# Router stage of a hybrid encoder step: tile norm one tile behind its projection, integer slot arithmetic, residual stored early and added to

## The chip, the cores and the metric

The kernel runs on one NeuronCore of a Trainium2 chip. The metric is the device time of one execution in microseconds (us), the median of several executions. PE is TensorE (matmuls and transposes), DVE is VectorE, ACT is ScalarE, POOL is GpSimd and SP is SyncE, which here only issues DMAs. DMAs that POOL issues run through the software queue, those of SP through the hardware queue; all of them share 16 DMA engines.

## The reference, cut to what matters

One layer is computed for 640 tokens of 1024 features: 512 of a prompt and 8 x 16 of samples. Two attention branches are merged and projected, the residual is added, and a mixture of 16 experts follows, of which each token takes two.

```python
x = x + g1 * mix                                            # mix = merged @ w_out
h = rms_norm(x, p["norm2_g"]) * (1 + sc2) + sh2
x = x + g2 * grouped_moe(h, ...)

affinity = softmax(hf @ w_router)
biased = affinity + b_router
group_score = top_k(biased.reshape(-1, 4, 4), 2)[0].sum(-1)  # 4 groups of 4 experts
best_group = argmax(group_score)
top_idx = top_k(where(in_group, biased, -inf), 2)[1]
top_w = affinity[top_idx] / sum(affinity[top_idx])
y = sum over e of gates[:, e] * ((silu(hf @ w_gate[e]) * (hf @ w_up[e])) @ w_down[e])
```

## The kernel before, in words

Each engine has an instruction stream of its own, written by hand, with semaphores between them. The tokens lie in NT = 5 tiles of 128; a tile's numbers are spread over the 128 partitions by token.

**Out projection and norm.** For each tile t PE computes two halves of 512 columns (`("wo", t, n)`, line 1976, 8 matmuls each). DVE's `residual(t)` multiplies each half by the gate g1 (line 1358) and adds it into `x1[:, t, :]` (line 1362). ACT squares and sums the tile and takes the square root (lines 1019 and 1021). DVE's `second_norm(t)` takes the reciprocal and makes `h2[t % 2]` with one multiply and one add on 1024 columns (lines 1374 and 1375). PE's `turn_h2(t)` transposes it in two groups of four (line 1540, a helper), ACT copies the groups out of PSUM as `h2T` (line 1028), and PE's `router_logits(t)` multiplies by the router's weights (line 1968, 8 matmuls of 16 columns, 16 records). DVE's `logit_rows(t)` copies the logits (line 1379). PE's order is: tile t's projection, the transposes of t-2, the logits of t-3. ACT's order is: square and square root of t, copies of t-2. POOL stores each h2 tile to memory (`h2_rows`), from where the experts gather rows. Meanwhile POOL loads the x rows and SP loads the first expert weights: three parts of expert 0 and one of expert 1 ahead of the projection, three more when it is done (`wo_done`), one more at `e_in`, one at `slots_ready`.

**Router.** All five tiles are then worked on together by short DVE instructions of 80 elements for each partition: softmax (`Exp` on ACT, line 1034, behind `e_in`), the bias `brb` (line 1400; it waits for `y_st`, the bias's DMA), the group and the two experts. `sel_ready` releases PE, which counts for each expert the tokens ahead of each token (`pre`, lines 1990 and 1993) and in all (`cnt`, line 1998). Meanwhile DVE computes the two weights of each token (lines 1436 to 1441). Then come the number of units of 64 rows of each expert, their running sum by four doubling steps of two instructions (lines 1452 to 1456), each entry's slot number, its unit (`found`, lines 1472 and 1473), its place in the unit (line 1474), and one-hot tables `in_job` (36 units, times the token and times the weight) and `at_pos` (128 places). `entries_ready` releases PE's ten f32 matmuls (line 2003, 20 records), which turn them into a table of unit by row: token, weight, and whether it is taken. DVE makes row numbers from it (lines 1484 to 1489) and raises `slots_ready`.

**Experts.** POOL gathers the rows of a unit with an indirect DMA (line 748), PE transposes them, and 28 units run one after the other: gate and up (line 2021), down (line 2032), with ACT and DVE between. POOL adds each unit's result into `expert_rows` in memory with an indirect adding DMA (line 765). Expert weights are loaded three experts ahead.

**End.** SP loads the five tiles of `expert_rows` (line 671). DVE multiplies each by g2 and adds `x1` (lines 1519 and 1520), and SP stores it to the output (line 674).

Of the kernel before, what the change touches and what calls it, by code (L numbers as in the profile page):

```python
# [27 lines left out]
I32 = mybir.dt.int32  # L28
# [50 lines left out]
NCF = 5 * 128 + 16 + 16 + 2 * UNITS + 2 * NT + 4  # L79
# [9 lines left out]
def host_constants():  # L89
# [17 lines left out]
    cf[:, c:c + 2 * NT] = 2 * token  # L107
    c += 2 * NT
# [28 lines left out]
def build(nc, a, o, scratch):  # L137

    ctx = ExitStack()
    with ctx:  # L140
# [49 lines left out]
        entry_token = view(at, 2 * NT)  # L190
        job_end, spare_row = view(at + 2 * NT, UNITS), view(at + 2 * NT + UNITS, 1)
        iota_p = view(at + 2 * NT + UNITS + 1, P)
        row_half = view(at + 2 * NT + UNITS + 1 + P, 1)
# [105 lines left out]
        entry_job, entry_pos = view(rt + 70, 10), view(rt + 250, 10)  # L299
        at_pos = view(O_TMP, 10 * P, "p (c q) -> p c q", q=P)  # L300
        in_job = view(O_TMP + 7168, 10 * 3 * UNITS, "p (c a j) -> p c a j", a=3, j=UNITS)
        dest = view(O_TMP + 1280, UNITS)
        cnt = view(rt + 80, 16); nt = view(rt + 96, 16)
        ends = [view(rt + 128 + 16 * i, 16) for i in range(2)]; base = view(rt + 160, 16)
        brb = view(rt + 274, 16)
# [195 lines left out]
        plan("slots", 1)  # L501
        marks["e"] = list(used)
# [23 lines left out]
        def read(key, ins):  # L526
# [29 lines left out]
                            "e_out sel_ready jobs_ready slots_ready wo_done".split())  # L556
        gx_ld = [sem(f"gate_half_loaded{g}") for g in range(2)]
# [59 lines left out]
        def _(sp):  # L617
# [44 lines left out]
            sp.wait_ge(h2_st[1], 32)  # L662
            expert_part(2, 2)
# [11 lines left out]
            sp.wait_ge(out_st, 16 * NT)  # L675
# [3 lines left out]
        def _(pool):  # L679
# [52 lines left out]
            pool.wait_ge(h2_ready, NT)  # L732
            spread(pool, g2, 5120, 1024, g2_ld)

            pool.dma_start(brb, a["b_router"].unsqueeze(0).broadcast_to([P, NE])).then_inc(y_st, 16)
# [33 lines left out]
            pool.sem_inc(y_all, 1)  # L769
            pool.wait_ge(rows_st, 160)  # L770
# [7 lines left out]
        def _(act):  # L778
# [237 lines left out]
            for t in range(NT + 2):  # L1016
# [5 lines left out]
                if t >= 2:  # L1022
                    u = t - 2
# [8 lines left out]

            act.wait_ge(e_in, 1)
            s.activation(R3["aff"], R3["lg"], ACT.Exp).then_inc(e_out, 100)

# [23 lines left out]
        def _(dve):  # L1059
# [305 lines left out]
            def second_norm(t):  # L1365
# [8 lines left out]
                step(v.scalar_tensor_tensor(h2[t % 2], x1[:, t, :], rstd2[:, t:t + 1], m[:, 1024:2048], ALU.mult, ALU.mult))  # L1374
                v.tensor_tensor(h2[t % 2], h2[t % 2], m[:, 0:1024], ALU.add).then_inc(h2_ready, 1)
# [59 lines left out]
            for i, oh in enumerate((oh1, oh2)):  # L1435
                step(v.tensor_tensor(t2, aff, oh, ALU.mult))
                step(v.tensor_reduce(aw[i], t2, X, ALU.add))
            step(v.tensor_tensor(den, aw[0], aw[1], ALU.add))
            step(v.reciprocal(rden, den))
            for i in range(2):  # L1440
                own(v.tensor_tensor(ew[:, :, i], aw[i], rden, ALU.mult))
# [34 lines left out]
            own(v.tensor_tensor(in_job[:, :, 0, :], in_job[:, :, 2, :], bcast(entry_token, wide, 2), ALU.mult))  # L1476
            own(v.tensor_tensor(in_job[:, :, 1, :], in_job[:, :, 2, :], bcast(ew.rearrange("p t i -> p (t i)"), wide, 2), ALU.mult))
            own(v.tensor_tensor(at_pos, bcast(iota_p, [P, 2 * NT, P], 1), bcast(entry_pos, [P, 2 * NT, P], 2), ALU.is_equal))
# [5 lines left out]
            own(v.tensor_copy(unit_w[:, 0:UNITS], r[:, 1, :]))  # L1484
# [611 lines left out]
```

## Time and profile before

| | us |
|---|---|
| median of 3 runs | 1232.77 (1230.63 to 1234.36) |
| the profiled execution, its own time | 1231.44 |
| its span, first to last instruction | 1229.6 |
| PE busy | 1082.2 (88%) |
| DVE busy | 389.3 (32%) |
| ACT busy | 240.1 (20%) |
| mean granted clock of PE | 0.949 |

Times in the profile count from the start of the span. A line such as L1976 is a line of the kernel before. The chain of waits is followed back from the last instruction: at each step to what released it. The granted clock is 1.00 for 2.4 GHz and 0.50 for 1.2 GHz. Matmul records overlap, so a step is timed from start to start. The share of DMA is the mean busy share of the 16 engines in the stretch.

### The profile page before, as it was taken

What the parts mean: (1) busy time and instruction counts of PE and PEld (TensorE: products, weight loads), DVE (VectorE), ACT (ScalarE), POOL (GpSimd) and SP (SyncE); (2) the same over time, 40 slices, a digit from 0 to 9 for tenths busy, and PEclk for the clock granted to TensorE, in tenths of its full rate; (3) what the DMA queues carried; (4) which work ended last, traced back from release to release, by engine and by line L of the source; (5) the groups of instructions that cost most, each with busy time, mean ns of one, the idle gap of its engine ahead of it and who ended that gap; (6) DMA issues with size and microseconds to landing.
All of it is one profiled execution on the core that took longest, in us unless ns stands there. A gap on an engine that the chain in (4) does not pass through costs nothing.

```text
span 1229.6 us, 21481 instructions
## 1 busy us (share of the span) xinstructions
PE 1082.2 (88%) x8615; PEld 726.7 (59%) x8615; DVE 389.3 (32%) x889; ACT 240.1 (20%) x480; POOL 143.7 (12%) x217
## 2 busy tenths in 40 slices
PE   5899999978878968899999999971999999999991
PEld 4445764456545745567767754561777676767670
DVE  2100839946667744300001002335111111111114
ACT  4111241135555324300000001120101010110100
POOL 0000200110000000200000010010222222222220
PEclk9899999999989979989999999965999999999996
DMA  9543763362010016890030028074597896999935
GB/s 344 200 146 121 263 226 119 114 203 92 1 69 1 7 66 246 246 288 8 1 137 1 1 74 304 35 252 167 154 327 256 261 381 202 327 375 382 373 105 188
DMA packets 103029, 217.03 MB, mean 177 GB/s; under 512 B 9477, under 2 KB 17749, under 8 KB 102694
## 3 DMA queue, kind: packets, MB, share of 16 engines
q1 hardware_dynamic: 91446, 184.41, 42.1%
q0 software_dynamic: 11504, 31.52, 9.4%
q8 instruction: 55, 0.90, 0.3%
q14 instruction: 24, 0.20, 0.1%
HBM read 196.86 MB, written 19.05 MB: 176 GB/s over the span
## 4 chain that ended last, share of the span: by engine, by line
PE 77%; DVE 7%; ACT 5%; DMA 5%; issue 4%; POOL 1%; SPq 0%; DVEq 0%; ACTq 0%; POOLq 0%
PE ps L2021 17%; PE ps L1928 10%; PE ps L1596 9%; PE ps L2032 8%; PE ps L1976 6%; PE ps L1939 6%; PE ps L1622 3%; PE ps L1641 3%; PE ps L1570 2%; PE ps L1540 2%; DMA mem<-in_w_branch_b 2%; PE ps L1723 2%; PE ps L2026 1%; ACT mem L926 1%; PE ps L1896 1%
## 5 line engine op out<-in xcount | busy, mean ns | idle before, releaser
L2021 PEld LDWEIGHTS ps<-mem 128*64 128x64 f32 x3584 | 198.3, 138 | 25.7 <-issue 22.3
L2021 PE MATMUL ps<-mem 128*64 128x128 f32 x3584 | 209.5, 275 | 2.9 <-issue 1.0
L1928 PE MATMUL ps<-mem 128*128 128x320 f32 x512 | 139.2, 432 | 1.1 <-DVEq L1311 1.1
L1928 PEld LDWEIGHTS ps<-mem 128*128 128x128 f32 x512 | 97.2, 190 | 41.7 <-issue 1.3
L1596 PE MATMUL ps<-mem 128*128 128x512 f32 (+1 forms) x320 | 113.3, 514 | 1.8 <-ACT mem L886 0.9
L2032 PE MATMUL ps<-mem 128*64 128x512 f32 x448 | 107.1, 597 | 4.6 <-DVE mem L1511 2.5
L1540 PE MATMUL ps<-mem 128*128 128x128 f32 x432 | 63.9, 291 | 32.7 <-DMA mem<-h_rows,mem 9.6
L1596 PEld LDWEIGHTS ps<-mem 128*128 128x128 f32 x320 | 54.1, 190 | 58.6 <-issue 58.6
L1347 DVE TENSOR_TENSOR mem<-mem,ps 128x320 f32<-128x320 f32 x32 | 15.6, 489 | 198.9 <-PE ps L1939 198.9
L1540 PEld LDWEIGHTS ps<-mem 128*128 128x128 f32 x432 | 53.2, 151 | 42.0 <-issue 17.4
L1939 PE MATMUL ps<-mem 128*128 128x320 f32 x256 | 73.5, 446 | 3.1 <-DMA mem<-in_w_branch_b 2.9
L1509 DVE TENSOR_TENSOR mem<-mem,ps 128x128 f32<-128x128 f32 x56 | 16.2, 289 | 188.2 <-PE ps L2021 188.2
L1976 PE MATMUL ps<-mem 128*128 128x512 f32 x160 | 71.0, 605 | 2.1 <-POOL mem L723 2.1
L1939 PEld LDWEIGHTS ps<-mem 128*128 128x128 f32 x256 | 50.2, 197 | 25.3 <-DMA mem<-in_w_branch_b 3.5
L1053 ACT ACTIVATE mem<-ps,mem 128x512 f32<-128x512 f32 x28 | 19.3, 688 | 185.9 <-PE ps L2032 185.9
L2032 PEld LDWEIGHTS ps<-mem 128*64 128x64 f32 x448 | 31.1, 136 | 40.8 <-issue 40.8
L1976 PEld LDWEIGHTS ps<-mem 128*128 128x128 f32 x160 | 30.8, 194 | 40.5 <-issue 40.5
L1010 ACT ACTIVATE mem<-ps 128x320 f32<-128x320 f32 x32 | 14.0, 438 | 191.9 <-PE ps L1928 191.9
L765 POOL DMA_INDIRECT expert_rows<-mem x28 | 44.8, 1602 | 23.3 <-POOL mem L763 23.3
L1511 DVE COPY mem<-ps 128x128 f32<-128x128 f32 x56 | 16.4, 292 | 95.7 <-PE ps L2026 95.7
L1174 DVE MAX8 mem<-mem 128x8 f32<-128x644 f32 (+3 forms) x65 | 40.9, 630 | 2.0
L1622 PE MATMUL ps<-mem 128*128 128x512 f32 x80 | 37.8, 632 | 3.4 <-DVE mem L1109 3.4
(282 smaller groups left out, 1168.8 us busy)
## 6 DMA issues: line engine op xcount, KB each, us to landing
mem<-in_w_exp_gate SPq DMA_DIRECT2D x16, 2048.0 KB, 12.6
mem<-in_w_exp_up SPq DMA_DIRECT2D x16, 2048.0 KB, 18.1
mem<-in_w_exp_down SPq DMA_DIRECT2D x16, 2048.0 KB, 22.4
mem<-in_w_ada SPq DMA_DIRECT2D x12, 2048.0 KB, 13.9
mem<-in_w_in SPq DMA_DIRECT2D x9, 2048.0 KB, 13.3
mem<-in_cache_b_k SPq DMA_DIRECT2D x8, 1024.0 KB, 5.5
mem<-in_cache_b_v SPq DMA_DIRECT2D x8, 1024.0 KB, 7.8
mem<-in_w_out SPq DMA_DIRECT2D x2, 2048.0 KB, 11.8
```

Of the source, the lines that this page charges most:

```text
L765: pool.indirect_dma_start(y_halves, bass.IndirectOffsetOnAxis(ap=idx_out, axis=0), yj, None, compute_op=ALU.add).then_inc(y_st, 16)
L1174: step(v.max(top8, sc))
L1540: last = tr(dst[:, P * k:P * k + P], b, ident)
L1570: last = mm(b[32 * j:32 * j + 32, 0:P], w, x_, start=(k == 0), stop=(k == KD), skip_group_check=True)
L1596: last = mm(b[:, 0:w], hT[:, k, P * t:P * t + P], slab_k[n][:, k, 0:w], start=(k == 0), stop=(k == KD - 1))
L1622: last = mm(b, hT[:, k, P * t:P * t + P], slab_k[n_qa][:, k, :], start=(k == 0), stop=(k == KD - 1))
L1641: last = mm(b[:, 0:320], slab_k[n][:, k, P * m:P * m + P], hT[:, k, 320 * h:320 * h + 320], start=(k == 0), stop=(k == KD - 1))
L1928: last = mm(b[:, 0:320], w[:, k, P * (m % 4):P * (m % 4) + P], hT[:, k, 320 * h:320 * h + 320], start=(k == 0), stop=(k == KD - 1))
L1939: last = mm(b[:, 0:320], slab_4[slab_no[s_] % NSLAB][:, k, P * m:P * m + P], rows_of[:, k, 320 * h:320 * h + 320], start=(k == 0), stop=(k ...
L1976: last = mm(b, mergedT[:, k, P * t:P * t + P], slab_k[sn][:, k, :], start=(k == 0), stop=(k == KD - 1))
L2021: last = mm(b[UNIT * h:UNIT * h + UNIT, 0:P], x_, w[:, k, 256 * h + P * c:256 * h + P * c + P], start=(k == 0), stop=(k == KD - 1), skip_g ...
L2032: last = mm(bank(7)[UNIT * n:UNIT * n + UNIT, :], hidT[c][:, UNIT * h:UNIT * h + UNIT], w[:, 2 * h + c, 512 * n:512 * n + 512], start=(c = ...
```

## The change

- **Norm.** `second_norm(t)` works on two halves of 512 columns and raises `h2_ready` for each; DVE runs it right behind `residual(t)`. PE has `turn_h2(t-1)` between the two halves of tile t's projection and `router_logits(t-1)` behind them; ACT copies `h2T` of t-1 behind the square root of t.
- **Softmax.** ACT loads the table for Exp explicitly ahead of its wait for `e_in`. The bias is loaded by POOL ahead of the router's weights, into memory that is free by then.
- **Slot table.** The running sum is one scan instruction. Unit and place of an entry come from its integer slot number by a shift and a mask. `in_job` holds whole numbers in bf16: the token in two parts (128 x (token // 64) and 2 x (token % 64)) and the mark; `at_pos_b` is bf16. PE's ten slot matmuls are bf16; DVE adds the two token parts.
- **Weights.** The weights of the tokens are computed behind `slots_ready`, and go through ten further f32 matmuls of 36 columns (`slot_w`), for which ACT copies `at_pos_b` to f32. SP issues the weight part behind `slots_ready` only when the first gather has landed and the weights are there.
- **End.** In the norm's loop POOL stores `x1` to the outputs behind each h2 tile. At the end DVE only multiplies by g2, and POOL adds the product to the output in memory with an adding DMA; SP issues the loads as before and no stores.

The diff, cut to its core:

```diff
-            for t in range(NT):
-                sp.wait_ge(e_out, 100 + t + 1)
-                sp.dma_start(out_rows("y", t), ysum[t]).then_inc(out_st, 16)
...
+            sp.wait_ge(hx_ld, 16)
+            sp.wait_ge(unit_w_ready, 1)
             expert_part(2, 2)
...
+            pool.dma_start(brb, a["b_router"].unsqueeze(0).broadcast_to([P, NE])).then_inc(y_st, 16)
             pool.dma_start(wr, a["w_router"].rearrange("(k p) n -> p k n", k=KD)).then_inc(wr_ld, 16)
             for t in range(NT):
-                pool.wait_ge(h2_ready, t + 1)
+                pool.wait_ge(h2_ready, 2 * t + 2)
                 pool.dma_start(h2d[P * t:P * t + P, :], h2[t % 2]).then_inc(h2_st[t % 2], 16)
+                pool.dma_start(out_rows("y", t), x1[:, t, :]).then_inc(x1_st, 16)
...
+            pool.wait_ge(x1_st, 16 * NT)
+            for t in range(NT):
+                pool.wait_ge(e_out, 100 + t + 1)
+                pool.dma_start(out_rows("y", t), ysum[t], accum_op=ALU.add).then_inc(out_st, 16)
...
-            for t in range(NT + 2):
+            for t in range(NT + 1):
                 if t < NT:
                     act.wait_ge(x1_ready, t + 1)
...
-                if t >= 2:
-                    u = t - 2
+                if t >= 1:
+                    u = t - 1
...
+            load_exp_and_ln()
             act.wait_ge(e_in, 1)
             s.activation(R3["aff"], R3["lg"], ACT.Exp).then_inc(e_out, 100)
+            act.wait_ge(entries_ready, 1)
+            s.activation(at_pos, at_pos_b, ACT.Copy).then_inc(at_pos_ready, 1)
+            act.wait_ge(unit_w_ready, 1)
...
-                step(v.scalar_tensor_tensor(h2[t % 2], x1[:, t, :], rstd2[:, t:t + 1], m[:, 1024:2048], ALU.mult, ALU.mult))
-                v.tensor_tensor(h2[t % 2], h2[t % 2], m[:, 0:1024], ALU.add).then_inc(h2_ready, 1)
+                for n in range(2):
+                    c = slice(512 * n, 512 * n + 512)
+                    step(v.scalar_tensor_tensor(h2[t % 2][:, c], x1[:, t, c], rstd2[:, t:t + 1], m[:, 1024 + 512 * n:1536 + 512 * n],
+                                                ALU.mult, ALU.mult))
+                    v.tensor_tensor(h2[t % 2][:, c], h2[t % 2][:, c], m[:, c], ALU.add).then_inc(h2_ready, 1)
...
-            for t in range(NT + 3):
+            for t in range(NT + 1):
                 if t < NT:
                     residual(t)
-                if 1 <= t <= NT:
-                    second_norm(t - 1)
-                if t >= 3:
-                    logit_rows(t - 3)
+                    second_norm(t)
+                if t >= 1:
+                    logit_rows(t - 1)
...
-            step(v.tensor_copy(ends[0], njobs))
-            for k, d in enumerate((1, 2, 4, 8)):
-                src, dst = ends[k % 2], ends[(k + 1) % 2]
-                own(v.tensor_copy(dst[:, 0:d], src[:, 0:d]))
-                own(v.tensor_tensor(dst[:, d:NE], src[:, d:NE], src[:, 0:NE - d], ALU.add))
-                own.settle()
+            step(v.tensor_tensor_scan(ends[0], njobs, njobs, 0.0, ALU.add, ALU.max))
...
-            step(v.tensor_tensor(found, bcast(job_end, wide, 1), bcast(entries, wide, 2), ALU.is_le))
-            step(v.tensor_reduce(entry_job, found, X, ALU.add))
-            own(v.scalar_tensor_tensor(entry_pos, entry_job, -float(UNIT), entries, ALU.mult, ALU.add))
+            step(v.tensor_copy(entry_slot, entries))
+            own(v.tensor_scalar(entry_job, entry_slot, UNIT.bit_length() - 1, None, ALU.logical_shift_right))
+            step(v.tensor_scalar(entry_pos, entry_slot, UNIT - 1, None, ALU.bitwise_and))
...
-            own(v.tensor_copy(unit_w[:, 0:UNITS], r[:, 1, :]))
-            own(v.tensor_scalar(ids[:, 0:UNITS, 0], r[:, 0, :], row_half, None, ALU.add))
+            step(v.tensor_copy(slot_token, r[:, 0, :]))
+            step(v.tensor_tensor(slot_token, slot_token, r[:, 1, :], ALU.add))
+            own(v.tensor_scalar(ids[:, 0:UNITS, 0], slot_token, row_half, None, ALU.add))
...
-                step(v.tensor_tensor(c, c, g2[t == SMP], ALU.mult))
-                v.tensor_tensor(c, c, x1[:, t, :], ALU.add).then_inc(e_out, 1)
+                v.tensor_tensor(c, c, g2[t == SMP], ALU.mult).then_inc(e_out, 1)
...
-            for t in range(NT + 3):
-                if t < NT:
-                    for n_, sn in enumerate((n0, n1)):
+            for t in range(NT + 1):
+                for n_, sn in enumerate((n0, n1)):
+                    if t < NT:
                         b = may_fill(("wo", t, n_))
...
-                if 2 <= t < NT + 2:
-                    turn_h2(t - 2)
+                    if n_ == 0 and t >= 1:
+                        turn_h2(t - 1)
...
-                    router_logits(t - 3)
+                    router_logits(t - 1)
...
+            pe.wait_ge(weights_ready, 1)
+            pe.wait_ge(at_pos_ready, 1)
+            b = may_fill("slot_w")
+            for c in range(2 * NT):
+                last = mm(b[:, 0:UNITS], at_pos[:, c, :], in_job_w[:, c], start=(c == 0), stop=(c == 2 * NT - 1))
+            filled("slot_w", last)
```

## Rows read from the trace of the kernel before

**Rows 1.** Stretches: length, busy time (count) by engine, clock, DMA share, GB/s.
```profile
806.00:811.00 5.00, 2.97 (x28) 2.88 (x27) 4.54 (x8) 2.53 (x5) 0.22 (x1) 1.00 0.71 206
811.00:824.40 13.40, 12.95 (x62) 12.76 (x60) 2.58 (x5) 2.39 (x4) 5.79 (x12) 0.50 1.03 384
886.00:1205.00 319.00, 311.05 (x3911) 228.94 (x3909) 49.13 (x132) 33.05 (x79) 78.97 (x107) 1.00 0.86 295
1205.00:1229.60 24.60, 0.00 (x0) 0.00 (x0) 11.89 (x10) 0.00 (x0) 1.60 (x1) 0.54 0.63 225
```

**Rows 2.** Chain of waits, 725 to 880 us: start, us, what.
```profile
731.80 43.13 PE ps L1976 x96
774.94 0.87 PE ps L1540 x8
775.81 13.74 PE ps L1976 x32
790.42 1.69 PE ps L1968 x16
...
806.06 0.70 DVE mem L1358
```

**Rows 3.** Timeline, 728 to 800 us: start, us, instruction, idle before and releaser.
```profile
746.79 0.69 DVE L1358 TENSOR_TENSOR mem<-ps,mem 128x512 f32<-128x512 f32 x1 [16.54 <-DMA mem<-in_x_sample]
...
752.50 0.29 ACT L1021 ACTIVATE mem<-mem 128x1 f32<-128x1 f32 x1
```

**Rows 4.** Timeline of ACT, 785 to 880 us.
```profile
809.06 1.29 ACT L1028 ACTIVATE mem<-ps 128x512 f32<-128x512 f32 x2
...
825.21 1.28 ACT L1034 ACT_TABLE_LOAD   x1 [7.42 <-DVEq L1394]
```

**Rows 5.** Timeline of PE, 785 to 880 us.
```profile
811.94 3.43 PE L1968 MATMUL ps<-mem 128*128 128x16 f32 x16
815.21 1.95 PE L1540 MATMUL ps<-mem 128*128 128x128 f32 x8
...
836.05 0.28 PE L1998 MATMUL ps<-mem 128*128 128x16 bf16 x5
```

**Rows 6.** Chain of waits of the whole span, restart after an idle stretch.
```profile
538.81 9.64 PE ps L1939 x24
...
565.68 8.61 PE ps L1939 x32
```

**Rows 7.** Timeline of DVE, 800 to 870 us.
```profile
829.33 0.24 DVE L1400 TENSOR_TENSOR mem<-mem 128x80 f32<-128x80 f32 x1 [1.79 <-DMA mem<-in_b_router]
```

**Rows 8.** Stretches of the slot table, columns as in rows 1.
```profile
835.85:837.52 1.67, 0.48 (x10) 0.39 (x10) 1.47 (x8) 0.00 (x0) 0.00 (x0) 0.50 0.77 285
838.62:839.93 1.31, 0.00 (x0) 0.00 (x0) 1.14 (x10) 0.00 (x0) 0.00 (x0) 0.50 0.00 0
842.12:843.33 1.21, 0.00 (x0) 0.00 (x0) 1.14 (x3) 0.00 (x0) 0.00 (x0) 0.50 0.00 0
846.33:851.03 4.70, 4.60 (x20) 4.34 (x20) 0.00 (x0) 0.00 (x0) 0.00 (x0) 0.50 0.00 0
852.12:860.60 8.48, 0.00 (x0) 0.03 (x1) 0.00 (x0) 0.00 (x0) 1.24 (x2) 0.50 0.75 278
```

**Rows 9.** DMA, 1202.6 to 1205.6 us, a gather alone: tenths busy; queue, MB, share.
```profile
DMA  0000000000000000000000084959889855201000
...
q0 software_dynamic: 80, 0.26, 23.8%
```

**Rows 10.** Chain of waits, 1190 to 1231 us.
```profile
1210.93 3.52 DMA mem<-expert_rows
```

**Rows 11.** DMA, 1219 to 1229 us, last stores: packets, MB, share.
```profile
q1 hardware_dynamic: 719, 2.58, 63.6%
```

**Rows 12.** DMA, 886 to 1205 us, expert stage.
```profile
q0 software_dynamic: 5903, 13.88, 18.9%
```

**Rows 13.** DMA, 1207 to 1211 us, an adding scatter alone.
```profile
q0 software_dynamic: 144, 0.26, 50.9%
```

More of the change, by code:

```diff
@@ L78 @@
 O_CF = O_H + 5120
-NCF = 5 * 128 + 16 + 16 + 2 * UNITS + 2 * NT + 4
+NCF = 5 * 128 + 16 + 16 + 2 * UNITS + 4 * NT + 4
 O_CB = O_CF + NCF
@@ L106, in host_constants @@
     token = np.repeat(np.arange(TOK).reshape(NT, P).T, 2, axis=1)
-    cf[:, c:c + 2 * NT] = 2 * token
-    c += 2 * NT
+    cf[:, c:c + 2 * NT] = 128 * (token // 64)
+    cf[:, c + 2 * NT:c + 4 * NT] = 2 * (token % 64)
+    c += 4 * NT
     cf[:, c:c + UNITS] = UNIT * (1 + np.arange(UNITS))
@@ L189, in build @@
         at = O_CF + 545 + UNITS
[L190 to L193, printed above, removed]
+        entry_part = [view(at + 2 * NT * i, 2 * NT) for i in range(2)]
+        at += 4 * NT
+        job_end, spare_row = view(at, UNITS), view(at + UNITS, 1)
+        iota_p = view(at + UNITS + 1, P)
+        row_half = view(at + UNITS + 1 + P, 1)
         ident_b = bview(O_CB, 128)
@@ L298, in build @@
         slotf = view(rt + 60, 10, "p (t i) -> p t i", t=NT)
[L299 to L302, printed above, removed]
+        entry_job, entry_pos, entry_slot = (view(rt + i, 10).bitcast(I32) for i in (70, 250, 260))
+        at_pos = view(O_CB, 10 * P, "p (c q) -> p c q", q=P)
+        at_pos_b = bview(O_TMP + 7168, 10 * P, "p (c q) -> p c q", q=P)
+        in_job = bview(O_TMP + 7168 + 5 * P, 10 * 3 * UNITS, "p (c a j) -> p c a j", a=3, j=UNITS)
+        in_job_w = view(O_TMP + 7168 + 5 * P + 15 * UNITS, 10 * UNITS, "p (c j) -> p c j", j=UNITS)
+        assert 7168 + 5 * P + 25 * UNITS <= N_TMP
+        dest, slot_token = view(O_TMP + 1280, UNITS), view(O_TMP + 1280 + UNITS, UNITS)
         cnt = view(rt + 80, 16); nt = view(rt + 96, 16)
         ends = [view(rt + 128 + 16 * i, 16) for i in range(2)]; base = view(rt + 160, 16)
-        brb = view(rt + 274, 16)
+        brb = view(st, 16)
         sel_b = bview(rt + 290, 80, "p (t e) -> p t e", t=NT)
@@ L501, in build @@
         plan("slots", 1)
+        plan("slot_w", 2)
         marks["e"] = list(used)
@@ L556, in build @@
                             "e_out sel_ready jobs_ready slots_ready wo_done".split())
+        weights_ready, at_pos_ready, unit_w_ready = (sem(n) for n in "weights_ready at_pos_ready unit_w_ready".split())
+        x1_st = sem("x1_st")
         gx_ld = [sem(f"gate_half_loaded{g}") for g in range(2)]
@@ L1434, in _ @@
             dve.sem_inc(sel_ready, 1)
[L1435 to L1441, printed above, removed]
             dve.wait_ge(h2_st[0], 48)
@@ L1483, in _ @@
             own(v.memset(ids[:, UNITS:UNITS + 2, :], 0))
-            own(v.tensor_copy(unit_w[:, 0:UNITS], r[:, 1, :]))
-            own(v.tensor_scalar(ids[:, 0:UNITS, 0], r[:, 0, :], row_half, None, ALU.add))
+            step(v.tensor_copy(slot_token, r[:, 0, :]))
+            step(v.tensor_tensor(slot_token, slot_token, r[:, 1, :], ALU.add))
+            own(v.tensor_scalar(ids[:, 0:UNITS, 0], slot_token, row_half, None, ALU.add))
             own(v.tensor_scalar(dest, r[:, 2, :], -1.0, None, ALU.add))
             own.settle()
-            step(v.scalar_tensor_tensor(dest, dest, spare_row, r[:, 0, :], ALU.mult, ALU.subtract))
+            step(v.scalar_tensor_tensor(dest, dest, spare_row, slot_token, ALU.mult, ALU.subtract))
             step(v.tensor_scalar(ids[:, 0:UNITS, 1], dest, -1.0, row_half, ALU.mult, ALU.add))
             dve.sem_inc(slots_ready, 1)
+            for i, oh in enumerate((oh1, oh2)):
+                step(v.tensor_tensor(t2, aff, oh, ALU.mult))
+                step(v.tensor_reduce(aw[i], t2, X, ALU.add))
+            step(v.tensor_tensor(den, aw[0], aw[1], ALU.add))
+            step(v.reciprocal(rden, den))
+            for i in range(2):
+                own(v.tensor_tensor(ew[:, :, i], aw[i], rden, ALU.mult))
+            own.settle()
+            own(v.tensor_tensor(in_job_w, in_job[:, :, 2, :], bcast(ew.rearrange("p t i -> p (t i)"), wide, 2), ALU.mult))
+            own.settle()
+            dve.sem_inc(weights_ready, 1)
+            r = result(dve, "slot_w")
+            v.tensor_copy(unit_w[:, 0:UNITS], r[:, 0:UNITS]).then_inc(unit_w_ready, 1)
             def hold(sm, val):
@@ L2002, in _ @@
             for c in range(2 * NT):
-                last = mm(b[:, 0:3 * UNITS], at_pos[:, c, :], in_job[:, c].rearrange("p a j -> p (a j)"),
+                last = mm(b[:, 0:3 * UNITS], at_pos_b[:, c, :], in_job[:, c].rearrange("p a j -> p (a j)"),
                           start=(c == 0), stop=(c == 2 * NT - 1))
             filled("slots", last)
+            pe.wait_ge(weights_ready, 1)
[4 more added lines that the diff above has]
+            filled("slot_w", last)
             pe.wait_ge(slots_ready, 1)
```

17 lines of the change are left out of this document (8 added, 9 removed).

## The prediction

> **What bounds the kernel now.** I read the page first, then the stretches by stage, then the chain of waits from the out projection to the first expert, then the timelines of DVE, ACT and PE in it, and last the DMA answers. The stretches [rows 1] show an expert stage in which PE works 311 of 319 us; the change does not touch it, so it moves as a block. What can change is the time before its first matmul and the 24.6 us behind it, in which PE does nothing. Ahead of it, PE streams the out projection without a gap from 731.80 until DVE reads the last tile at 806.06 (five tiles of 16 matmuls, with transposes and logits between) [rows 2], at a granted clock of 1.00 (2.4 GHz), which falls to 0.50 (1.2 GHz) when only small matmuls are left [rows 1]. Then DVE's string of short instructions sets the pace, then the first gather.
>
> **Out projection and norm.** Before, tile t's transposes stand two tiles behind its projection and its logits three. After, `turn_h2(t-1)` stands between the halves of tile t and `router_logits(t-1)` right behind tile t. Two waits appear.
>
> First: DVE begins the first residual at 746.79, when the x rows have landed, and ACT ends the first square root at 752.8 [rows 3]. A half of the norm is two instructions on 512 columns, 0.69 each by the residual's on as many [rows 3], behind a short reciprocal: the halves are ready at 754.6 and 756.0. PE has finished three half tiles by 743.9 (24 of the first 96 matmuls, 10.3 us at the later pace of 13.74 for 32, and a slow start of 1.9 [rows 2]) and stands for 10.7 us. With four transposes behind the second half, `wo(1,1)` starts at 756.9.
>
> Second: ACT's loop for tile t does square and square root of t, which need all of tile t's projection, and only then the copies of `h2T(t-1)`, for which `router_logits(t-1)` waits. From the end of the last tile to the end of these copies the same order took 806.0 to 810.35 (copies begin at 809.06 and take 1.29) [rows 2, 4]; before, PE had other tiles to work on. I take 4.55 with the semaphores. Per tile at full clock: 6.87 (half of 13.74) + 0.87 transposes + 4.55 + 1.69 logits [rows 2] = 14.0 us, against 9.4 without the wait.
>
> The clock: a pause shorter than this, 2 us idle in a stretch of 5 with transposes and logits, was followed by 0.50 [rows 1], and logits at 0.50 took 3.43 rather than 1.69 [rows 2, 5]. The restart behind an idle stretch cost 24 matmuls 9.64 us, where 32 take 8.61 (6.46 for 24): 3.2 us; at 731.80 it cost 43.13 - 3 x 13.74 = 1.9 [rows 2, 6]. I take 2.5 for the restart and 1.5 for logits that may begin before the fall, so 4.0 more per tile (between 1.9 and 4.9). `wo(1,1)` then ends at 756.9 + 3.43 + 2.5 = 762.8, and `wo(4,1)` three periods of 18.0 later, at 816.8: 10.8 us late. Behind it: wait 4.55, logits 3.43, transposes 1.95 [rows 5], a copy and its waits 0.9, logits 3.43, 0.1 to DVE: 14.4 us. Before it was 806.0 to 824.35 = 18.4, since two tiles were still to be turned. So DVE has the last logits at 831.2: 6.8 us **late**. POOL's five more stores and SP's weights behind `wo_done` (10.8 us later) are not needed for 20 us and more.
>
> **Softmax to slot table**, all on DVE at the end of the path:
> - The table load of `Exp` goes ahead of the wait, under the last logits: -1.28 [rows 4].
> - The router bias is issued ahead of the norm's stores: its wait of 1.79 goes [rows 7].
> - The weights' instructions move behind `slots_ready`: 1.67 us [rows 8], of which PE's counts, ready 0.6 behind the selection (five matmuls end at 836.33 [rows 5]), give only -1.1.
> - One scan for nine instructions of 1.31 us [rows 8]. The trace has no scan; between one small instruction (0.15, 1.31 over nine) and no gain; I take 0.22 by the nearest, short ones: -1.1.
> - Integer shift and mask for compare, sum and multiply: three short instructions, 0.5, for 1.21 [rows 8]: -0.7. The tables of the same size in bf16 are taken at the same DVE time: between half of it and all.
> - Slot matmuls: 20 records in 4.70 us [rows 8] become ten in bf16. Five bf16 matmuls of 16 columns took 0.28 [rows 5], 0.06 each; the f32 record took 0.23. I take 0.1 each and 0.35 of waits, 1.35 (0.9 to 2.7): -3.35.
> - Copy and add of the two token parts, less one copy moved away: +0.4.
>
> Sum: -8.9 us (-7 to -10). `slots_ready` comes 2.1 us early.
>
> The explicit table load is where the Trainium skill differs from the trace: "ScalarE: Activation LUTs", section "What ACT_TABLE_LOAD costs", counts a drain of about 1.38 us on top of the load. Here Exp followed its load at once. By that page the gain would be 2.7 and the total 1.4 lower; the sum keeps the row's 1.28.
>
> **To the first expert.** Before, 8.48 us from `slots_ready` to PE's first transpose [rows 8]: the gather was issued beside a 2 MB weight; SP now holds that weight back until the gather has landed and `unit_w_ready`, about 7 us; expert 2 needs it over 20 us later. A lone gather ended 2.9 us after its issue (issued at 1202.63, packets until slice 37 of 40 of its stretch, 1205.4, and the semaphore [rows 9]): PE could go at 4.2. But the weights' matmuls now stand ahead of the transpose on PE: 1.67 + a 0.55 table + 0.2, then 20 f32 records whose time at 0.50 is the 4.3 us of their weight loads [rows 8], whatever the columns: 6.9 us. Gain -1.5 (0 to -4). ACT's copy of `at_pos`, about 1.5 us, is over by then, and ACT's wait for `unit_w_ready` holds back only a Silu that has no input yet.
>
> **The last stores.** From the issue of the loads at 1210.93 the first tile takes 3.52 [rows 10]; then DVE's ten instructions, 11.89 [rows 1], and 3.2 us for the last store and the closing. Five of the ten go. In their place POOL adds 2.62 MB to the outputs. Prices in engine-us per MB (share x stretch x 16): plain stores 0.636 x 10 x 16 / 2.58 = 39.5 [rows 11]. The expert stage's software queue: 0.189 x 319 x 16 = 965 for 13.88 MB [rows 12], some 26.5 gathers and as many adding scatters; a lone gather costs 0.238 x 3 x 16 = 11.4 [rows 9], so a scatter 25.0 per 0.262 MB, 95 per MB. A lone scatter: 0.509 x 4 x 16 = 32.6, 124 per MB [rows 13]. The five adds thus keep 16 engines busy 6.5 us at the plain price, 15.6 at the loop's, 20.3 at the lone one's. Scatter rows have 2 KB, tile rows 4 KB; I take 14.5, close to the loop's price, as five adds in a row pay the start once. They start 6.1 us behind the loads' issue (3.52 + 1.2 + an estimated 1.4 for issue and start), beside 1.9 us of remaining loads, and end at 6.1 + 1.9 + 14.5 + 0.35 = 22.9, against 18.7 (1210.93 to 1229.6): **+4.2** (-5.6, when DVE's last multiply sets the end, to +10.0).
>
> The Trainium skill speaks against this part: "DMA: Bandwidth & Descriptors", section "Rules for kernel authors", has an accumulating DMA read its destination and write it later. Taken as twice the plain work, an estimate from that page, the adds would take 13.0 and the sum be 1.5 lower; the loop's row, at 2.4 times, is a little dearer.
>
> **Sum.** +6.8 - 8.9 - 1.5 + 4.2 = +0.6 against the profiled execution's 1231.44, so 1232.0; that execution lies 1.3 below the median of the three runs, so 1233.3 stands beside 1232.77: **1233 us**, no change. (0.3%, 3.7 us, is about what a measurement can tell.)
>
> **Rivals**, each against the median:
> 1. *The clock holds at 1.00 through the waits.* For it: over 806 to 811, with 2 us of idle, it was 1.00. Against it: it fell right then, and the waits are longer [rows 1]. Then 14.0 per tile, `wo(4,1)` at 802.3, logits at 812.1 (-12.2); the weights' matmuls take half, so -3.8 to the expert: -12.2 - 8.9 - 3.8 + 4.2 = -20.7: 1212 us.
> 2. *The adds run at the plain price.* For it: they go in rows of 4 KB, in order. Against it: the loop's 95 per MB [rows 12]. Then -5.6: 1223.5 us.
> 3. *The adds cost what a lone scatter does* [rows 13]: +10.0, 1239 us. For it: five transfers, each behind its own multiply, may each pay a start. Against it: the loop's scatters, with other transfers beside them, cost less. It decides from 17.6 us of adds on (14.5 and 3.1 more), where the sum passes +3.7.
> 4. *The clock does not come back between the waits*, as from 811.00 on [rows 1]. Then a tile takes 4.55 + 13.7 + 1.95 + 3.43 = 23.7, and the logits come 25 late: +18.7, 1251 us. Against it: 16 projection matmuls in a row, which brought the clock back at 731.80.
> 5. *The load at Exp stays* beside the explicit one: the change saves nothing there, 1234.6 us.
>
> **Chances.** Forecast 0.38 (own range 1227 to 1239: three periods at 1.9 rather than 4.0 on the one side, at 4.9 with a costly scan and slow slots on the other); rival 1 0.12, 2 0.20, 3 0.14, 4 0.08, 5 0.08. The range leaves out rivals 1 and 4, 0.20: 1222 to 1240. Faster: 0.12 + 0.20 + 0.04 of the forecast's lower end = 0.36. Slower: 0.14 + 0.08 + 0.04 = 0.26. Same: 0.30 + 0.08 = 0.38.
>
> **What would show it.** PE idle for some 10 us at 744, and 4.5 us ahead of the logits in each of four tiles, waiting for ACT's copies; a granted clock that alternates there; last logits near 831 and `slots_ready` near 850; no wait for the bias; slot matmuls in about 1 us; gather landed before PE's weights' matmuls end; last load to end 22 to 23 us, with the software queue full. A clock of 1.00 between 750 and 815, or adds at under 60 engine-us per MB, would make the forecast wrong on the fast side; more than 110, or a clock of 0.50 throughout, on the slow side.

## The result, and the profile after

The change made the kernel slower. Its median is 1259.85 us (1254.98 to 1262.33, 4 runs), against 1231.70 (1228.96 to 1234.36, 4 runs) for the kernel before beside it: ratio 1.0232, 95% interval 1.0201 to 1.0263. The prediction was 1233 us, with a range of 1222 to 1240.

The profiled execution has a span of 1258.9 us, 29.3 more than before. Cut at the same points of both kernels, the difference lies in two places:

| from | to | before | after | difference | forecast |
|---|---|---|---|---|---|
| start | DVE's last copy of logits begins | 824.35 | 853.11 | **+28.8** | +6.8 |
| last copy | `slots_ready` | 27.8 | 18.7 | -9.1 | -8.9 |
| `slots_ready` | first expert's first transpose | 8.5 | 7.0 | -1.5 | -1.5 |
| first transpose | issue of the last loads by SP | 350.3 | 349.4 | -1.0 | 0 |
| that issue | end of the span | 18.7 | 30.7 | **+12.0** | +4.2 |

Softmax to slot table and the way to the first expert are the forecast's to a few tenths. The two outer parts are not. The expert stage, which the forecast moved as a block, came out 1.0 us shorter; no run tells why. Of the 28.8 us, 0.8 lie ahead of the projection, which PE begins at 732.63 here and at 731.80 before [rows 2]; two executions of one and the same code begin it up to 3.7 us apart (732.07 and 728.36 in two of the runs below).

**Out projection.** First the timeline of PE in the kernel after, where the stage begins (start, us, instruction, and in brackets the idle time before it and what ended it):

```profile
732.63 22.54 PE L1996 MATMUL ps<-mem 128*128 128x512 f32 x48 [2.08 <-POOL mem L729]
755.04 0.66 PE L1560 MATMUL ps<-mem 128*128 128x128 f32 x4
756.43 0.66 PE L1560 MATMUL ps<-mem 128*128 128x128 f32 x4 [0.73 <-DVE mem L1394]
756.92 7.03 PE L1996 MATMUL ps<-mem 128*128 128x512 f32 x16
```

The first row is the one on which the prediction went wrong. It is what PE does before it must wait for the first norm, three half tiles, and it is 48 records long, 22.5 us: a half tile is 16 records and 6.87 us, a tile 32 records and 13.74. PE stands for 0.7 us here, not for 10.7. The chain of waits then shows the tiles that follow:

```profile
757.08 6.87 PE ps L1996 x16
763.95 4.62 issue
768.57 3.57 PE ps L1988 x16
772.14 9.79 PE ps L1996 x16
781.93 0.87 PE ps L1560 x8
782.80 6.88 PE ps L1996 x16
...
794.24 3.15 PE ps L1988 x16
797.39 9.11 PE ps L1996 x16
806.50 0.88 PE ps L1560 x8
807.38 6.88 PE ps L1996 x16
...
818.82 3.59 PE ps L1988 x16
822.42 8.55 PE ps L1996 x16
830.97 0.87 PE ps L1560 x8
831.84 6.88 PE ps L1996 x16
...
843.29 3.59 PE ps L1988 x16
```

Each tile ends with a pause of PE (763.95 to 768.57, 789.68 to 794.24, and so on, four of them of 4.6 us), logits of 3.15 to 3.59 us where the kernel before has 1.69 [rows 2], and a half tile that takes 8.55 to 9.79 where the next takes 6.88. From logits to logits it is 25.7, 24.6 and 24.5 us. What PE waits for stands in ACT's timeline of one such pause, where Square and Sqrt of tile 2 come ahead of the copies of the transposed tile 1:

```profile
791.40 1.06 ACT L1031 ACTIVATE mem<-mem 128x1024 f32<-128x1024 f32 x1 [23.04 <-DVEq L1379]
...
792.59 0.29 ACT L1033 ACTIVATE mem<-mem 128x1 f32<-128x1 f32 x1
792.79 1.29 ACT L1040 ACTIVATE mem<-ps 128x512 f32<-128x512 f32 x2
```

ACT had stood for 23 us by then; tile 1's transposes ended at about 782.8, and their copies could have been made at once. The stretches of the same tile (length, busy time and count of PE, PEld, DVE, ACT and POOL, granted clock, share of DMA, GB/s) show the clock:

```profile
789.68:794.24 4.56, 0.00 (x0) 0.00 (x0) 2.64 (x5) 2.52 (x5) 0.00 (x0) 1.00 0.00 0
794.24:797.39 3.15, 3.15 (x17) 3.15 (x18) 1.70 (x3) 0.00 (x0) 1.05 (x2) 0.58 0.01 5
797.39:806.51 9.12, 9.12 (x19) 3.88 (x19) 0.17 (x1) 0.00 (x0) 0.00 (x0) 0.77 0.28 113
```

It is still 1.00 (2.4 GHz) in the pause, and 0.58 and 0.77 as means of the two stretches behind it, so mostly 0.50 (1.2 GHz) in the logits and in the first part of the next projection.

**Router.** The pieces of the forecast are plain in the timelines of ACT, DVE and PE:

```profile
849.48 1.28 ACT L796 ACT_TABLE_LOAD   x1 [0.17 <-ACT mem L1040]
853.99 0.27 ACT L1047 ACTIVATE mem<-mem 128x80 f32<-128x80 f32 x1 [3.22 <-DVEq L1412]
```

```profile
863.28 0.19 DVE L1463 TENSOR_TENSOR_SCAN mem<-mem 128x16 f32<-128x16 f32 x1
...
870.37 0.18 DVE L1490 COPY mem<-ps 128x36 f32<-128x36 f32 x1 [1.24 <-issue]
```

```profile
869.24 1.08 PE L2023 MATMUL ps<-mem 128*128 128x108 bf16 x10 [7.20 <-DVEq L1486]
874.32 4.48 PE L2030 MATMUL ps<-mem 128*128 128x36 f32 x20 [4.00 <-DVEq L1509]
```

The table load is over before the last logits, and Exp takes 0.27 with nothing in front (before, the load stood there [rows 4]); the scan takes 0.19; the slot matmuls take 1.08 in place of the 4.70 of [rows 8]. The weights' matmuls end at 878.8, where the first expert begins.

**End.** From SP's timeline, POOL's, the DMA view of 1237 to 1249 us (tenths busy and GB/s in 40 slices), and the listing of line 141, which closes the program (durations in ns, then the start):

```profile
1228.17 2.25 SPq L681 DMA_DIRECT2D mem<-expert_rows  x5
```

```profile
1238.32 0.84 POOL L780 DMA_DIRECT2D out<-mem  x1 [0.41 <-DVE mem L1540]
```

```profile
DMA  9999998999999999999999999999999999999950
GB/s 205 218 218 218 218 205 164 205 191 218 205 205 218 205 219 191 205 218 218 205 191 205 205 218 205 218 218 218 218 218 191 218 205 218 218 218 205 218 96 14
```

```profile
L141 POOLq DRAIN  x1: 8652/8652/8652, 1250.0 to 1250.0; - x1
```

The adds keep the engines full, mostly at 205 to 218 GB/s, until shortly before 1249, and POOL's wait for them is over at 1250.0, 21.8 us behind the loads' issue. Then POOL's sequencer takes 8.65 us to close, and in them no engine and no transfer does anything. The same instruction stood in the kernel before, where POOL's program ended ahead of the others:

```profile
L140 POOLq DRAIN  x1: 9305/9305/9305, 1211.3 to 1211.3; - x1
```

There it was over at 1220.6, 9 us before the end of the span, and cost nothing.

### The profile page after: what moved, and what is told of

Its sections match the earlier page's. It is cut to its first block, busy times and chain, and to the rows that moved or that the text cites. A ratio compares the mean times of both kernels' runs of the same rounds, so it can differ in the third digit from the quotient of the medians.

```text
span 1258.9 us, 21512 instructions
## 1 busy us (share of the span) xinstructions
PE 1096.0 (87%) x8620; PEld 735.0 (58%) x8625; DVE 384.3 (31%) x889; ACT 241.1 (19%) x481; POOL 150.5 (12%) x227
## 3 DMA queue, kind: packets, MB, share of 16 engines
q0 software_dynamic: 12944, 36.77, 10.7%
## 4 chain that ended last, share of the span: by engine, by line
PE 77%; DVE 7%; ACT 6%; DMA 5%; issue 4%; SPq 0%; POOL 0%; DVEq 0%; ACTq 0%; POOLq 0%
PE ps L2047 16%; PE ps L1948 10%; PE ps L1616 9%; PE ps L2058 8%; PE ps L1959 6%; PE ps L1996 4%; PE ps L1642 3%; PE ps L1661 3%; PE ps L1560 2%; PE ps L1590 2%; DMA mem<-in_w_branch_b 2%; DMA mem<-in_x_sample 2%; PE ps L1743 2%; PE ps L1988 1%; PE ps L2052 1%
## 5 line engine op out<-in xcount | busy, mean ns | idle before, releaser
L2047 PEld LDWEIGHTS ps<-mem 128*64 128x64 f32 x3584 | 198.4, 138 | 24.9 <-issue 21.2
L1948 PEld LDWEIGHTS ps<-mem 128*128 128x128 f32 x512 | 97.2, 190 | 41.8 <-issue 1.5
L1616 PEld LDWEIGHTS ps<-mem 128*128 128x128 f32 x320 | 54.1, 190 | 58.6 <-issue 58.6
L1996 PE MATMUL ps<-mem 128*128 128x512 f32 x160 | 78.6, 651 | 2.1 <-POOL mem L729 2.1
L1560 PEld LDWEIGHTS ps<-mem 128*128 128x128 f32 x432 | 54.5, 154 | 31.1 <-DVE mem L1105 9.2
L1959 PEld LDWEIGHTS ps<-mem 128*128 128x128 f32 x256 | 50.1, 197 | 25.4 <-DMA mem<-in_w_branch_b 3.5
L1996 PEld LDWEIGHTS ps<-mem 128*128 128x128 f32 x160 | 33.0, 211 | 42.2 <-issue 42.2
L1191 DVE MATCH_REPLACE8 mem<-mem 128x644 f32<-128x644 f32 (+3 forms) x65 | 39.9, 613 | 0.0
```

The source lines that it names most:

```text
L1191: step(v.match_replace(sc, top8, sc, TAKEN))
L1560: last = tr(dst[:, P * k:P * k + P], b, ident)
L1616: last = mm(b[:, 0:w], hT[:, k, P * t:P * t + P], slab_k[n][:, k, 0:w], start=(k == 0), stop=(k == KD - 1))
L1948: last = mm(b[:, 0:320], w[:, k, P * (m % 4):P * (m % 4) + P], hT[:, k, 320 * h:320 * h + 320], start=(k == 0), stop=(k == KD - 1))
L1959: last = mm(b[:, 0:320], slab_4[slab_no[s_] % NSLAB][:, k, P * m:P * m + P], rows_of[:, k, 320 * h:320 * h + 320], start=(k == 0), stop=(k ...
L1996: last = mm(b, mergedT[:, k, P * t:P * t + P], slab_k[sn][:, k, :], start=(k == 0), stop=(k == KD - 1))
```

## The experiments

Each is the changed kernel with the edit shown; ratios are to the kernel before on the same chip.

### ACT's order

```diff
             for t in range(NT + 1):
-                if t < NT:
-                    act.wait_ge(x1_ready, t + 1)
-                    own(s.activation(sq_junk, x1[:, t, :], ACT.Square, accum_out=ssum2[:, t:t + 1]))
-                    own.settle()
-                    s.activation(rstd2[:, t:t + 1], ssum2[:, t:t + 1], ACT.Sqrt, scale=1.0 / D, bias=eps).then_inc(sum2_ready, 1)
                 if t >= 1:
                     u = t - 1
...
                     act.sem_inc(h2T_ready, 1)
+                if t < NT:
+                    act.wait_ge(x1_ready, t + 1)
+                    own(s.activation(sq_junk, x1[:, t, :], ACT.Square, accum_out=ssum2[:, t:t + 1]))
+                    own.settle()
+                    s.activation(rstd2[:, t:t + 1], ssum2[:, t:t + 1], ACT.Sqrt, scale=1.0 / D, bias=eps).then_inc(sum2_ready, 1)
```

> The changed kernel with one edit: ACT copies the transposed activations of tile t-1 out of PSUM before it takes the Square and Sqrt of tile t, not behind them. Theory A (the order on ACT makes PE wait at every tile, and the wait also lowers the clock): the 4.5 us ahead of each tile's router logits (789.73 to 794.24 in the trace after) go, the granted clock stays at 1.00, and the period of a tile falls from about 24.6 to 13.74 + 0.87 + 1.7 = 16.3 us; over four tiles with what the last pays anyway, the last logits copy goes from 853.1 back to about 825 and the time to about 1232 (1228 to 1237). Rival B (the lag of a single tile itself is too short: PE waits for norm, transposes and copies in whatever order ACT takes them): the wait stays above 3 us and the time above 1250. Rival C (the stage is late for the wo slabs or x_sample, not for ACT): no change.

Measured: 1232.59 us, ratio 1.0006 (0.9991 to 1.0021), so 27.3 less than the changed kernel. The stretch from 761 to 810 us, columns as above, and PE's timeline in it:

```profile
761.00:810.00 49.00, 49.00 (x169) 25.76 (x167) 17.45 (x30) 7.91 (x15) 3.18 (x6) 1.00 0.16 65
```

```profile
777.26 1.85 PE L1988 MATMUL ps<-mem 128*128 128x16 f32 x16
778.96 7.11 PE L1996 MATMUL ps<-mem 128*128 128x512 f32 x16
...
793.66 1.85 PE L1988 MATMUL ps<-mem 128*128 128x16 f32 x16
```

PE is busy for 49.00 of 49 us at 1.00, and the period is 793.66 - 777.26 = 16.4 us. Theory A holds; the lag of a single tile is long enough for the tiles in between once ACT's order is right.

### The clock's part of it

```diff
+                    if t < NT - 1:
+                        b = may_fill("pre")
+                        for k in range(5):
+                            mm(b, mergedT[:, k, 0:P], slab_k[n0][:, k, :], start=True, stop=True)
                     router_logits(t - 1)
```

> The changed kernel with five extra fp32 matmuls of 512 columns (10 records, 4.3 us at full clock) on PE ahead of the logits of tiles 0 to 2, where PE now waits 4.5 us for ACT; their result goes to a PSUM bank that nothing reads before it is overwritten, and no work is left out. Theory A (the wait itself costs 4.5 us a tile, and the clock that falls in it another 4 us): PE stays busy, the clock stays at 1.00, the logits take 1.7 instead of 3.2 to 3.6 us and the next half tile 6.9 instead of 9.1 to 9.8, so that three tiles of about 24.6 become about 20.8 and the time falls by 9 to 13 us, to 1247 to 1251. Rival B (the clock's fall costs nothing that the wait didn't cost: the extra matmuls only fill the wait): within 2 us of 1260. Rival C (they lengthen the stage): up to 3 x 4.3 = 13 us slower.

Measured: 1248.75 us, ratio 1.0134 (1.0104 to 1.0165): 11.1 less than the changed kernel, with more work in it. The stretch and PE's timeline:

```profile
768.00:819.00 51.00, 50.43 (x164) 25.67 (x165) 13.28 (x23) 5.05 (x10) 3.18 (x6) 1.00 0.16 62
```

```profile
784.10 4.46 PE L2009 MATMUL ps<-mem 128*128 128x512 f32 x10
788.84 1.96 PE L1988 MATMUL ps<-mem 128*128 128x16 f32 x16 [0.29 <-ACTq L1043]
790.65 7.11 PE L1996 MATMUL ps<-mem 128*128 128x512 f32 x16
```

The wait for ACT is as it was (0.3 us of it is left behind the extra matmuls), but the clock is 1.00 throughout and the half tile behind it takes 7.1 us, not 9. So of the 27.3 us that the wrong order costs, at least 11 are the clock's (the fourth pause was left as it is, and its logits still take 3.6 us) and up to 16 the pauses themselves.

### The old norm pipeline

The norm on whole rows, transposes two tiles behind, logits three, as in the kernel before; the rest stays changed.

```diff
-            for t in range(NT + 1):
+            for t in range(NT + 3):
...
-                    if n_ == 0 and t >= 1:
-                        turn_h2(t - 1)
+                if 2 <= t < NT + 2:
+                    turn_h2(t - 2)
...
-                    router_logits(t - 1)
+                    router_logits(t - 3)
```

> The changed kernel with the out projection's norm pipeline of the kernel before (norm a tile behind, transposes two behind, logits three behind, the norm on whole rows); all else stays as changed. Theory A (nearly all of the 28.8 us by which the last logits copy is later comes from this stage's new order): last logits copy at about 824 and the time 1231 (1228 to 1235), as before the change, since the end's +12 and the -10.5 of softmax to slot table about cancel. Rival B (the late stage comes from the stores of the residual on POOL's queue, which stay here): the copy stays later than 840 and the time above 1245.

Measured: 1229.40 us, ratio 0.9989 (0.9967 to 1.0011). PE's last logits end at 825.1, as before the change (824.3):

```profile
821.49 3.57 PE L1986 MATMUL ps<-mem 128*128 128x16 f32 x16 [0.36 <-DVE mem L1395]
```

Theory A holds, and the stores on POOL's queue, which stay, are not the cause.

### The old end

```diff
-                pool.dma_start(out_rows("y", t), ysum[t], accum_op=ALU.add).then_inc(out_st, 16)
+                sp.dma_start(out_rows("y", t), ysum[t]).then_inc(out_st, 16)
...
-                v.tensor_tensor(c, c, g2[t == SMP], ALU.mult).then_inc(e_out, 1)
+                step(v.tensor_tensor(c, c, g2[t == SMP], ALU.mult))
+                v.tensor_tensor(c, c, x1[:, t, :], ALU.add).then_inc(e_out, 1)
```

The stores of `x1` in the norm's loop go with it.

> The changed kernel with the end of the kernel before: DVE adds the residual and SP stores plainly; the residual isn't stored ahead. Theory A (the end lost 12.0 us: 3.4 by the adding transfers, 8.65 by POOL's closing drain, which starts behind them): from the last loads' issue to the end 18.7 instead of 30.7 us, and the time 1248 (1245 to 1251). Rival B (only the transfers' own price counts; the drain would follow any end): 27.3 us and the time 1256.5.

Measured: 1247.28 us, ratio 1.0109 (1.0066 to 1.0152), 12.6 less than the changed kernel. SP's issue of the loads, and POOL's closing line:

```profile
1229.24 2.25 SPq L681 DMA_DIRECT2D mem<-expert_rows  x5
```

```profile
L141 POOLq DRAIN  x1: 9305/9305/9305, 1229.6 to 1229.6; - x1
```

The span ends at 1248.0, so from the last loads' issue to the end it is 18.8 us again; POOL's drain is over at 1238.9, beside SP's stores. Theory A holds.

### Plain stores over POOL's queue

```diff
-                pool.dma_start(out_rows("y", t), ysum[t], accum_op=ALU.add).then_inc(out_st, 16)
+                pool.dma_start(out_rows("y", t), ysum[t]).then_inc(out_st, 16)
```

and DVE adds the residual, as in the edit before; the stores of `x1` go here too.

> The changed kernel with DVE adding the residual, as before the change, and plain stores, but issued and awaited by POOL, not by SP. This parts the two prices of the end. Theory A (adding costs 3.4 us of transfer, and the drain of 8.65 us comes with POOL's queue being the last, whatever kind of store): the last landing 18.3 us behind the issue of the last loads, the end 27 us behind it, and the time 1260 - 3.4 = 1256.5. Rival B (the drain belongs to the adding transfers): 18.7 us and the time 1248. Rival C (a plain store over POOL's queue is as slow as an adding one): 30.7 us and 1260.

Measured: 1255.72 us, ratio 1.0219 (1.0191 to 1.0247). The DMA view of 1232 to 1245 us, and the closing line:

```profile
DMA  9999999830499940019997000999800009999000
GB/s 429 429 403 403 391 391 416 353 151 13 189 416 429 416 164 0 0 76 403 416 403 315 0 0 38 441 403 403 328 0 0 0 0 378 403 416 403 13 0 0
```

```profile
L141 POOLq DRAIN  x1: 8325/8325/8325, 1244.8 to 1244.8; - x1
```

Full engines move 378 to 441 GB/s of plain stores (the first slices also hold the last loads) where they move 205 to 218 of adding ones, and here they pause between tiles, for DVE. The loads were issued at 1225.4, so POOL's wait for the stores is over 19.4 us behind, not 21.8; the end comes 27.9 behind, not 30.7. The drain is about as long without any adding store (8.33 us beside 8.65), and it counts because POOL's program ends last. The interval of the ratio overlaps that of the changed kernel, so it is the trace that bears out theory A.

### SP waits in POOL's place

```diff
-            pool.wait_ge(out_st, 16 * NT)
...
+            sp.wait_ge(out_st, 16 * NT)
```

> The changed kernel with one wait moved: SP, not POOL, waits for the adding stores to land. POOL still issues them, and has nothing behind the last issue. Theory A (POOL's closing drain lasts a fixed 8.65 us from when its program ends): it begins at about 1239 in place of 1250 and runs beside the transfers, so the end comes at the last landing plus SP's own tail, and the time falls by 6 to 8.7 us, to 1251 to 1254. Rival B (the drain waits for the queue's last transfer and lasts 8 to 9 us behind it, whoever waits): no change, 1260.

Measured: 1256.47 us, ratio 1.0194 (1.0164 to 1.0224): 3.4 less. By the profile the end comes 26.6 us behind the loads' issue (1227.7 to 1254.3) rather than 30.7; the two intervals overlap. Neither theory had this:

```profile
L141 POOLq DRAIN  x1: 15872/15872/15872, 1238.2 to 1238.2; - x1
...
L141 SPq DRAIN  x1: 7/7/7, 1249.0 to 1249.0; - x1
```

POOL's drain begins at 1238.2, as theory A had it, but lasts 15.87 us, to 1254.1: 5 us past the end of SP's wait for the last transfer. So its length is not fixed: begun with transfers of its queue under way it lasted until 5 us past SP's wait for them, begun with the queue empty it lasts 8.3 to 9.3 us. What it does in that time no row shows.

### The middle alone, and two ways to keep it

There are no new edits here. The old norm pipeline and the old end, taken together, leave of the change what stands from softmax to the slot weights.

> The changed kernel with both the norm pipeline and the end of the kernel before: what is left of the change is softmax to slot table and the slot weights. Theory A (this middle part alone is worth 27.7 - 18.7 = 9.0 us from the last logits copy to the slot table, and 1.5 us more to the first expert, and nothing takes it back later): 1231.7 - 10.5 = 1221 (1219 to 1224). Rival B (the experts' stage is bound by the weights' loads and gives it back): 1229 to 1232.

Measured: 1216.95 us, ratio 0.9893 (0.9852 to 0.9934).

The other way to it is ACT's order with the old end:

> The changed kernel with two edits: ACT copies the transposed tile t-1 before Square and Sqrt of tile t, and the end is that of the kernel before. The norm keeps the lag of a single tile. Theory A (order on ACT about -27, the end -12): 1221 (1217 to 1225), as with the old pipeline; a pipeline two tiles shorter gives nothing when PE is the bound. Rival B (the shorter pipeline also takes one tile's transposes and logits out of the tail): 1217 or less. Rival C (edits overlap, since an earlier start of the experts waits for their weights): above 1226.

Measured: 1220.97 us, ratio 0.9900 (0.9869 to 0.9931). Both were timed again, side by side:

> The same code as the run with the norm pipeline and the end of the kernel before, timed again in more rounds, beside the version with ACT's order mended, to tell whether the two differ. Theory A (PE is the bound in both, so the length of the norm pipeline gives nothing): both at 1219 to 1221, within 3 us of each other. Rival B (the first run's 1217 against 1221 is real, since the shorter pipeline waits for the norm at its first and last tile): 1217 against 1221 again.

Measured: 1215.81 us (1213.88 to 1220.71, 6 runs), ratio 0.9889 (0.9867 to 0.9912).

> The same code as the run with ACT's order mended and the end of the kernel before, timed again in more rounds. Theory A: 1219 to 1221, within 3 us of the old norm pipeline with the old end. Rival B: about 1221, 4 us above it.

Measured: 1220.35 us (1217.39 to 1224.59, 6 runs), ratio 0.9934 (0.9909 to 0.9958). The intervals just touch, and both pairs have the old pipeline 4 us ahead, so rival B is the likelier. Theory A's 1221 was too high by 4 to 5 for the old pipeline. From the last logits to the end of the slot weights' matmuls both profiles of that code have 25.7 to 25.8 us, as the changed kernel has (25.7), and from the loads' issue to the end 18.8 and 18.9, so the parts forecast came out. But they differ from each other ahead of them. The chain at the start of the projection, and the stretch from 732 to 734 us, columns as above, first of the one, then of the other:

```profile
729.69 41.44 PE ps L1993 x96
732.00:734.00 2.00, 2.00 (x6) 0.86 (x5) 0.00 (x0) 0.00 (x0) 0.00 (x0) 1.00 1.02 384
```

```profile
732.31 43.13 PE ps L1993 x96
732.00:734.00 2.00, 1.69 (x2) 0.71 (x3) 0.00 (x0) 0.00 (x0) 2.00 (x4) 0.61 0.80 231
```

In the first the projection starts at 729.7, the clock stays at 1.00 and it takes 90.5 to the last logits; in the second it starts at 732.3, the clock falls for a while, three tiles take 1.7 longer, and it is 92.9 to the last logits. The kernel before was of the second kind (731.8 and 92.5). Among profiles of the first kind the old pipeline has 90.5 and, in the run below, 90.7 to the last logits; the new one has 93.9 in the run with ACT's order, and 94.2 and 92.5 in the two runs here. So it is 2 to 4 us longer, and the waits that rival B names are there: PE stands 2.4 to 2.7 us for the first norm and 3.0 for the last, with the old pipeline only 2.0, for the last. Whether executions of the middle alone are of the first kind more often than those of the kernel before, and why, stays open.

### The table load back on the path

To the old pipeline with the old end:

```diff
-            load_exp_and_ln()
             act.wait_ge(e_in, 1)
+            load_exp_and_ln()
```

> The version with the norm pipeline and the end of the kernel before, with one edit more: ACT loads the table of Exp behind its wait for the logits, where the kernel before the change had it, not ahead of it. Theory A (the load costs its row, 1.28 us, when it is on the path, and nothing more): the last logits copy to the slot table 18.7 + 1.3 = 20.0 us, and the time 1.3 us above the version without the edit. Rival B (the load costs about twice that, with a drain of ACT that its row doesn't show): 21.4 us and 2.7 us.

Measured: 1220.78 us (1218.76 to 1224.87, 6 runs), ratio 0.9940 (0.9918 to 0.9962). ACT's timeline:

```profile
821.31 1.28 ACT L794 ACT_TABLE_LOAD   x1 [7.36 <-DVEq L1408]
822.60 0.27 ACT L1045 ACTIVATE mem<-mem 128x80 f32<-128x80 f32 x1
```

From PE's last logits to the end of the slot weights' matmuls it is 27.0 us (820.48 to 847.45), against 25.7 and 25.8 in the two profiles without the edit: 1.2 us for a load of 1.28. By the trace theory A holds. The medians of the two, timed side by side, lie 5.0 apart, and the edit's stretch doesn't account for 3.7 of these; against the earlier time of the same code (1216.95) it would be 3.8. The times alone would not have told A from B.

## Why the prediction was wrong

**Out projection (+6.8 forecast, +28.8 measured): the size of a tile.** The step that failed is "6.87 (half of 13.74) + 0.87 transposes + 4.55 + 1.69 logits [rows 2] = 14.0 us, against 9.4 without the wait". It took the 16 records of a half tile for a tile. An f32 matmul leaves two records in this trace: [rows 2] have 96 + 32 + 32 = 160 for the 80 matmuls of five tiles. So 13.74 is a tile, not two, and the same slip made "PE has finished three half tiles by 743.9", which is 754.3. The prediction's own rows had the test: five tiles at 9.4 would be 47 us, and PE took 74.2 (731.80 to about 806).

With that one number put right, the prediction's working gives what happened. The first wait shrinks to about 1 us (0.73 measured), so no restart is owed behind it: `wo(1,1)` starts at 756.9 and ends at 763.8 (measured 763.95); the period is 13.74 + 0.87 + 4.55 + 1.69 + 4.0 = 24.85 (measured: 24.9 as the mean of three); `wo(4,1)` ends at 838.3 (838.7); with the 14.4 behind it the logits are there at 852.7 (853.1). The mechanism, ACT's order, and its prices were right: the pauses are 4.6 (4.55), and the clock's 4.0 a tile, which the prediction took from between 1.9 and 4.9, is the mean of 4.8, 3.7 and 3.6, from logits and half tile against 1.69 and 6.87. That the order is the cause is shown by the run with ACT's copies first, and the clock's share by the run with the extra matmuls. A wait of 10.7 us at 744 did not occur.

**Softmax to slot table (-8.9, measured -9.1)** and **to the first expert (-1.5, -1.5).** Right, and the run with the middle alone keeps the gain, and more than it (15.7 and 13.4 us by the two timings, where these parts make 10.6); the excess is not explained. The slot matmuls take 1.2 with their issue (1.35 forecast), the scan 0.19 (0.22), unit and place 0.45 (0.5), the weights' matmuls 4.5 (4.3); the bias and the table load are waited for no longer. The table load's price, 1.28, is confirmed by the run that puts it back. The Trainium skill ("ScalarE: Activation LUTs", "What ACT_TABLE_LOAD costs") has a drain of about 1.38 us on top; here 1.2 us came back, on an ACT that had stood idle, and the trace decides.

**The last stores (+4.2, measured +12.0): a closing step that was left out.** The step that failed is "end at 6.1 + 1.9 + 14.5 + 0.35 = 22.9": it lets the program end 0.35 us behind the last transfer. POOL's wait for the transfers is over 21.8 us behind the loads' issue, so the price of the adds was a little high: what was forecast for them alone was 22.5. Then come 8.65 us of POOL's closing drain, which the kernel before hid beside SP's stores. The part that the adds cost by themselves is what parts the changed kernel from the run with plain stores over POOL's queue, 30.7 - 27.9 = 2.8 us by the profile; those stores wait for DVE's second instruction, which the adds save. With the tile and the drain put right the sum is 28.4 - 8.9 - 1.5 + 12.5 = +30.5, which is 1263 beside the median; 1260 was measured.

The Trainium skill ("DMA: Bandwidth & Descriptors", "Rules for kernel authors") has an adding DMA do a read and a later write; taken as twice the plain work, an estimate, that is 13.0 us. The rows agree: full engines move 205 to 218 GB/s where plain stores move 378 to 441, and at 205 the 2.62 MB take 12.8 us.

**The rivals.** None is what happened. The clock did not hold (1), but came back in each tile's projection (against 4). The adds took neither the plain price (2) nor the lone scatter's (3). The table load did go (5). All their totals rest on the wrong tile.

**The parts add up.** Against the changed kernel the old norm saves 30.4 us and the old end 12.6; against the middle alone the norm adds 30.3 (1247.28 - 1216.95) and the end 12.4 (1229.40 - 1216.95). So neither hides in the other, and the change's gain of about 1.1% is had by taking its middle alone: 1215.81 us, ratio 0.9889 (0.9867 to 0.9912), the best version here.

## What to carry to other kernels

Multiply a model of a stage back out to the stretch before the change that it was read from (tiles times the time of a tile) before taking differences from it: a count of records is not a count of matmuls. When a software pipeline is made shorter, go through every engine's own order: one instruction that waits for tile t, put ahead of the copies of t-1, stops PE, and the clock nearly doubles the price of each pause (4.0 us beside 4.55). An engine that is given the last step also brings its closing work to the end of the program, where nothing hides it.

## What was not expected of the hardware

- POOL's closing drain takes 8.3 to 9.3 us with its queue empty, and 15.9 when begun with adding stores under way; SP's takes 0.007 to 0.12, DVE's 1.26, PE's 1.68 to 1.71, ACT's 0.44.
- Five extra f32 matmuls in each of three pauses, 4.46 us of work a pause that nothing reads, made the kernel 11 us faster, since the clock stayed at 1.00.
- Executions of one code differ by where the clock stands when the projection starts: at 1.00 the first three tiles take 41.44 us, with a fall (0.61 from 732 to 734) 43.13.
